# Two of layer 1's modulation vectors summed by VectorE, with wider evacuations, fewer squares and no chunk loop

## The edit

- Vectors 7 and 8 are no longer 16 matmul units each. GpSimd loads their slabs in halves of 128x1024 into `ada[:, 0]`; VectorE multiplies each by the conditioning value of its partition and adds it to `fold`, once for each conditioning (128 steps in all, one to four in a half pair, from chunk 0's `down` to chunk 3's second `down` pair). TensorE then sums the partitions with a column of ones, two short units for each vector.
- Vector 6 keeps its 16 units, one in each half pair of chunk 1, with its slabs in `ada[:, 1]` and a new tile `thin`. The room comes from a smaller scratch for DMA descriptors (16 to 8 KB).
- PSUM is one tensor, and the copy, the sum, the squared ReLU and its split take two banks in one instruction.
- Squares of the residual and their sums are formed in the last chunk alone, where a norm reads them.
- The `down` loop is written out.

```diff
-WIDE_VECTORS = (5, 6, 7, 8, 11)
+WIDE_VECTORS = (5, 11)
+THIN_VECTOR = 6
+FOLDED = (7, 8)
+FOLD_LOADS = 2 * KT
+DMA_SCRATCH = 8192
...
+    ring = [ada[:, 0], ada[:, 1], ring_q[:, 0], ring_q[:, 1], thin[:, :]]
+    fold_in = ada[:, 0].rearrange("p (h n) -> p h n", h=2)
+    fold = ring_q
...
-            with eng.Fori(0, DOWN - closing) as i:
-                pair("down", m + UP + i, i, c, None, False)
             if closing:
-                pair("down", m + UP + DOWN - 1, DOWN - 1, c, None, final)
+                stage("clear", c)
+            for i in range(DOWN):
+                pair("down", m + UP + i, i, c, None, final and closing and i == DOWN - 1)
...
+    def squares_kept(kind, c):
+        return kind == "out" or c == CHUNKS - 1
...
+            def fold_load(load):
+                n, at_half = divmod(load, FOLD_LOADS)
+                k, h = divmod(at_half, 2)
+                if load < 2:
+                    pool.wait_ge(ada_used, used_before(THIN_VECTOR))
+                else:
+                    pool.wait_ge(folded, S * (load - 1))
+                pool.dma_start(fold_in[:, h, :], w_ada(FOLDED[n])[:, k, h * (D // 2):(h + 1) * (D // 2)])\
+                    .then_inc(fold_landed[h], 16)
...
+            def fold_sum(v, s):
+                pe.wait_ge(pick_set, 1 + S)
+                pe.wait_ge(folded, FOLD_STEPS * (FOLDED.index(v) + 1))
+                for q in range(4):
+                    mm = pe.matmul(ada_ps[32 * q:32 * q + 32, :], pick[:, s, :], fold[:, s, q * 512:(q + 1) * 512],
+                                   start=(s == 0), stop=(s == S - 1))
...
 # ScalarE
-                    for j in range(2):
-                        after(act, bank_freed, 4 * n + 2 * g + j - 1 - sums_left_out(l, kind))
-                        act.activation(tmp[:, j, :], pb[2 * g + j][:, TOK:2 * TOK], ACT.Copy).then_inc(tmp_ready, 1)
+                    after(act, bank_freed, 4 * n + 2 * g - sums_left_out(l, kind))
+                    act.activation(tmp[:, :, :], psum[:, 2 * g:2 * g + 2, TOK:2 * TOK], ACT.Copy).then_inc(tmp_ready, 2)
...
 # VectorE, in a half pair
                         for o in range(4 * g + 3, 4 * g + 7):
                             if not (last and o >= 8 or o == 3 and follows_norm(kind, i, c)):
                                 split_lo(n, o)
+                            if l == 0 and (o - 4 * g - 3) // S < len(FOLD_AT.get((c, kind, i, g), ())):
+                                fold_step(FOLD_AT[c, kind, i, g][(o - 4 * g - 3) // S], (o - 4 * g - 3) % S)
...
+                def fold_step(load, s):
+                    n, at_half = divmod(load, FOLD_LOADS)
+                    k, h = divmod(at_half, 2)
+                    cols = slice(h * (D // 2), (h + 1) * (D // 2))
+                    if s == 0:
+                        dve.wait_ge(fold_landed[h], 16 * (load // 2 + 1))
...
+                    else:
+                        dve.wait_ge(folded, S * (load - 2) + s + 1)
+                        dve.scalar_tensor_tensor(fold[:, s, cols], fold_in[:, h, :], cT[:, k, s:s + 1],
+                                                 fold[:, s, cols], ALU.mult, ALU.add).then_inc(folded, 1)
+
+                def both_summed(kind, n, g, l=l):
+                    done = 4 * n + 2 * g + 2 - sums_left_out(l, kind)
+                    dve.wait_ge(tmp_ready, done)
+                    dve.tensor_tensor(tsum[:, :, :], psum[:, 2 * g:2 * g + 2, 0:TOK], tmp[:, :, :], ALU.add)\
+                       .then_inc(bank_freed, 2)
...
+def fold_plan():
+    plan, first = {}, 0
+    for c in range(CHUNKS):
+        for kind in ("up", "down"):
+            for half in range(2 * UP):
+                i, g = divmod(half, 2)
+                loads = 1 + (kind == "down" and c < CHUNKS - 1 and g == 0)
+                if kind == "up" and (c == 0 or c == 2 and half < 2):
+                    loads = 2 * g * (c == 2)
+                if kind == "down" and c == CHUNKS - 1 and i > 1:
+                    loads = 0
+                if loads:
+                    plan[c, kind, i, g] = range(first, first + loads)
+                first += loads
...
+FOLD_SUMS = {(2, "up", 0, 0): FOLDED[0], (3, "down", 2, 0): FOLDED[1]}
```

More of the change, by code:

```diff
@@ L66 @@
 FIRST_ORDER = (0, 1, 2, 4, 3, 5)
-WIDE_VECTORS = (5, 6, 7, 8, 11)
+WIDE_VECTORS = (5, 11)
+THIN_VECTOR = 6
+FOLDED = (7, 8)
+FOLD_LOADS = 2 * KT
+FOLD_STEPS = FOLD_LOADS * S
+DMA_SCRATCH = 8192
 QUARTERS = 4
@@ L114, in build @@
 def build(nc, t):
-    at = [16640]
+    at = [DMA_SCRATCH + 256]
     def place(name, shape, dt, offset=None):
@@ L123, in place @@
         return nc.alloc_sbuf_tensor_at(name, list(shape), dt, offset=offset)
+    thin = place("thin", [P, D], f32)
     xT = place("xT", [P, KT, TOK], f32)
@@ L151, in build @@
     cT = place("cT", [P, KT, 32], f32)
+    craw_at = at[0]
     craw = place("craw", [P, S, KT], f32)
@@ L197, in build @@
     xsq = place("xsq", [P, S, D], f32, hs_at + 16384)
-    pb = [nc.alloc_psum_tensor(f"bank{n}", [P, 512], f32) for n in range(8)]
+    psum = nc.alloc_psum_tensor("bank", [P, 8, 512], f32)
+    pb = [psum[:, n, :] for n in range(8)]
     ada_ps, mod_ps = pb[4], pb[4][:, 0:32]
@@ L218, in build @@
     pre_landed = [sem(f"pre_landed{n}") for n in range(PRE_SLOTS)]
-    ada_landed = [sem(f"ada_landed{n}") for n in range(4)]
+    ada_landed = [sem(f"ada_landed{n}") for n in range(5)]
+    fold_landed = [sem(f"fold_landed{n}") for n in range(2)]
+    folded, pick_set = sem("folded"), sem("pick_set")
     hi_ready = sem("hi_ready")
@@ L273, in walk @@
             for i in range(UP):
-                pair("up", m + i, i, c, a + 20 + 4 * c + i if first or c == 0 else None, False)
-            stage("clear", c)
+                pair("up", m + i, i, c, a + 20 + i if c == 0 else None, False)
             closing = c == CHUNKS - 1
-            with eng.Fori(0, DOWN - closing) as i:
-                pair("down", m + UP + i, i, c, None, False)
             if closing:
-                pair("down", m + UP + DOWN - 1, DOWN - 1, c, None, final)
+                stage("clear", c)
+            for i in range(DOWN):
+                pair("down", m + UP + i, i, c, None, final and closing and i == DOWN - 1)
     def mixer_vector(layer):
@@ L321, in unit_slot, with units_of, used_before, slot_uses @@
     def unit_slot(v, k):
+        if v == THIN_VECTOR:
+            return (1, 4)[k % 2]
         return (k + 2 * (v == WIDE_VECTORS[0])) % 4 if v in WIDE_VECTORS else k % 2
+    def units_of(v):
+        return S if v in FOLDED else KT
+    def used_before(v):
+        return sum(units_of(w) for w in range(v))
+    def slot_uses(v, k):
+        return [(w, j) for w in range(PRE_JOBS // 4, v + 1) if w not in FOLDED for j in range(KT if w < v else k)
+                if unit_slot(w, j) == unit_slot(v, k)]
     def slot_freed(v, k):
-        before = [KT * w + j + 1 for w in range(PRE_JOBS // 4, v + 1) for j in range(KT if w < v else k)
-                  if unit_slot(w, j) == unit_slot(v, k)]
-        return before[-1] if before else 4 * PRE_JOBS - 1 + k
+        if not slot_uses(v, k):
+            return 4 * PRE_JOBS - 1 + k
+        w, j = slot_uses(v, k)[-1]
+        return used_before(w) + j + 1
     def units_landed(v, k):
[L335 to L348, removed]
+        return len(slot_uses(v, k)) + 1
+    def units_inside(l, kind, i, a, c, g):
+        if a is not None and kind == "out":
+            return [(a // 4, 4 * (a % 4) + 2 * g + u) for u in range(2)]
+        if a is not None and g == 1:
+            return [(a // 4, 4 * i + u) for u in range(2 if follows_norm(kind, i, c) else 0, 4)]
+        if l == 0 and c == 1:
+            return [(THIN_VECTOR, half_of(kind, i, g))]
+        if l == 0 and (c, kind, i, g) in FOLD_SUMS:
+            return [(FOLD_SUMS[c, kind, i, g], s) for s in range(S)]
+        return []
+    def vector_closed(l, kind, i, a, c):
+        last = [units_inside(l, kind, i, a, c, g) for g in range(2)]
+        return next((v for units in last for v, k in units if k == units_of(v) - 1), None)
     def vectors_done(layer, vector):
@@ L373, in res_tiles, with norm_before, squared_tiles, closes_norm @@
         return layer * RES_LAYER + KT * (c + 1)
+    def norm_before(layer, c):
+        return 2 * layer + (c >= 0)
     def ssq_base(layer, c):
-        return (layer * (1 + CHUNKS) + c + 1) * (1 + KT) - 2 * (2 * layer + (c >= 0))
+        return norm_before(layer, c) * (KT - 1)
+    def squared_tiles(layer, c):
+        return norm_before(layer, c) * KT
     def sums_left_out(layer, kind):
         return 2 * (2 * layer + (kind in ("up", "down"))) + 4 * OPEN_PAIRS
-    def closes_norm(kind, i, g):
-        return g == 1 and isinstance(i, int) and (kind == "out" and i == OUT - 1 or kind == "down" and i == DOWN - 1)
+    def squares_kept(kind, c):
+        return kind == "out" or c == CHUNKS - 1
+    def closes_norm(kind, i, c, g):
+        return g == 1 and squares_kept(kind, c) and i == (OUT if kind == "out" else DOWN) - 1 and kind != "up"
```

(144 more changed lines are left out.)

8 lines of the change are left out of this document (3 added, 5 removed).

## What the kernel has to compute

```python
D_MODEL, DEPTH, D_FF = 2048, 2, 4 * 2048

for l in range(DEPTH):
    mod_ctx = (silu(c_ctx) @ w_ada[l] + b_ada[l])[None, None, :]   # w_ada[l]: 2048 x 12288
    mod_lat = (silu(c) @ w_ada[l] + b_ada[l])[:, None, :]
    ...
def trunk_layer(x, mod, lp, ...):
    shift1, scale1, gate1, shift2, scale2, gate2 = split(mod, 6)
    h = rms_norm(x, g_attn) * (1 + scale1) + shift1
    proj = h @ w_in                                # then conv, global and windowed attention
    ...
    x = x + gate1 * (concat([y_conv, y_g, y_w]) @ w_out)
    h2 = rms_norm(x, g_mlp) * (1 + scale2) + shift2
    x = x + gate2 * (square(relu(h2 @ w_mlp1)) @ w_mlp2)
```

## The kernel as it stood

| | |
|---|---|
| median of 3 runs | 2276.07 us (2275.89 to 2277.03) |
| span of the profiled execution | 2273.1 us |
| TensorE busy | 2221.1 us (98%) |
| VectorE busy | 1448.4 us (64%) |
| ScalarE busy | 1140.3 us (50%) |
| GpSimd busy | 95.6 us (4%) |

### One profiled run, no edit

How to read it: one execution, slowest core, us unless ns; L and a number is a source line. 1 busy time by engine, 2 the same in 40 slices (tenths; PEclk the granted TensorE clock), 3 DMA queues, 4 the chain that set the end, 5 groups by cost and what they waited for, 6 DMA issues and landing times. The chain is left out here.

```text
span 2273.1 us, 36235 instructions
## 1 busy us (share of the span) xinstructions
PE 2221.1 (98%) x13534; PEld 1828.8 (80%) x13534; DVE 1448.4 (64%) x2481; ACT 1140.3 (50%) x1890; POOL 95.6 (4%) x185
## 2 busy tenths in 40 slices
PE   6899999999999999999999999999999999999998
PEld 3577777778877887887787777887788888888887
DVE  2377765755655665565567876676566666666665
ACT  2255664644544444454456466665445545445444
POOL 1000100000000000000000000000000000000000
PEclk8899999999999999999999999999999999999999
DMA  9998878887588578758756877667756556656653
GB/s 377 406 365 304 298 275 316 310 319 260 185 306 323 186 246 309 259 185 305 276 186 239 309 290 282 225 203 260 255 187 187 186 185 186 188 184 200 190 186 106
DMA packets 398512, 570.70 MB, mean 251 GB/s; under 512 B 10232, under 2 KB 356464, under 8 KB 377648
## 3 DMA queue, kind: packets, MB, share of 16 engines
q1 hardware_dynamic: 372368, 398.77, 53.4%
q0 software_dynamic: 23712, 168.08, 18.6%
q10 hardware_dynamic: 2304, 2.10, 0.3%
HBM read 565.76 MB, written 3.15 MB: 250 GB/s over the span
## 5 line engine op out<-in xcount | busy, mean ns | idle before, releaser
L1219 DVE TENSOR_TENSOR lo<-raw,hi 128x1024 fp32r<-128x1024 f32 x688 | 824.7, 1223 | 428.1 <-ACT hi L889 427.0
L889 ACT ACTIVATE hi<-raw 128x1024 fp32r<-128x1024 f32 x688 | 709.7, 1054 | 449.4 <-PE bank L646 308.1
L643 PE MATMUL bank<-act,hi 128*128 128x512 f32 x2304 | 724.7, 396 | 1.2 <-DVE tsum L1426 1.2
L643 PE MATMUL bank<-hs,hi 128*128 128x512 f32 x2048 | 647.0, 397 | 0.2
L646 PEld LDWEIGHTS bank<-act,lo 128*128 128x128 f32 x2304 | 432.8, 188 | 102.3
L646 PEld LDWEIGHTS bank<-hs,lo 128*128 128x128 f32 x2048 | 384.7, 188 | 91.0
L646 PE MATMUL bank<-act,lo 128*128 128x256 f32 x2304 | 452.6, 278 | 0.0
L646 PE MATMUL bank<-hs,lo 128*128 128x256 f32 x2048 | 402.4, 278 | 0.0
L643 PEld LDWEIGHTS bank<-act,hi 128*128 128x128 f32 x2304 | 350.7, 189 | 5.6 <-issue 3.4
L643 PEld LDWEIGHTS bank<-hs,hi 128*128 128x128 f32 x2048 | 311.5, 189 | 20.8 <-issue 20.2
L981 ACT ACTIVATE tmp<-bank 128x256 f32<-128x256 f32 x328 | 108.0, 381 | 357.9 <-PE bank L646 294.3
(11 more groups left out here) (179 smaller groups left out, 1360.0 us busy)
## 6 DMA issues: line engine op xcount, KB each, us to landing
raw<-in_w_mlp SPq DMA_DIRECT2D x256, 1024.0 KB, 6.2
ada<-in_w_ada POOLq DMA_DIRECT2D x120, 1024.0 KB, 7.5
raw<-in_w_in SPq DMA_DIRECT2D x56, 1024.0 KB, 5.9
ring_q<-in_w_ada POOLq DMA_DIRECT2D x40, 1024.0 KB, 11.5
raw<-in_w_out SPq DMA_DIRECT2D x32, 1024.0 KB, 5.5
pre_a<-in_w_ada SPq DMA_DIRECT2D x32, 512.0 KB, 10.8
pre_q<-in_w_ada SPq DMA_DIRECT2D x16, 512.0 KB, 10.6
ada<-in_w_ada SPq DMA_DIRECT2D x16, 512.0 KB, 10.6
```

What stands on the lines that cost most here:

```text
L643: pe.matmul(pb[2 * g + j][:, :], hi[:, h, k, j * P:(j + 1) * P], acts[:, k_, :], start=(k_ == 0), stop=False)
L889: act.activation(hi[:, o % 4, :, :], raw_chunk(n, o, s, sub), ACT.Copy).then_inc(hi_ready, 1)
L1219: dve.tensor_tensor(lo[:, o % 4, :, :], raw_chunk(n, o, s, sub), hi[:, o % 4, :, :].bitcast(f32), ALU.subtract).then_inc(lo_ready, 1)
```

## Forecast, written ahead of the run

TensorE was taken to bound layer 0's MLP, so only removed TensorE work counts: 28 units x 0.915 = 25.6 us less, with no stall and nothing from the other parts, giving 2251 us, between 2245 and 2262.

## On the chip

Faster: a run takes 1.0% less time than it did.

The kernel with the change takes 2254.36 us (median of 4 runs, 2254.09 to 2254.80) against 2276.55 us for the kernel before beside it: a ratio of 0.990 with a 95% interval of 0.9888 to 0.9912, 22.2 us less. The forecast was 2251 us, 2245 to 2262.

What follows compares the result with a forecast made beforehand.

Steps and rivals of the forecast that it cites:

- TensorE alone sets the time of this stretch: Layer 0's MLP: TensorE busy all 50 of 50 us, VectorE 34.33, so only removed TensorE work shortens it.
- VectorE has room: Layer 0's MLP: VectorE fits the 128 multiply-adds; a four-step half overruns by under 1 us, with no TensorE stall.
- the estimate of 1.26 us for a step: VectorE's 128x1024 multiply-add in layer 0's MLP: about 1.26 us, from 479 ns plus 768 x 1.016.
- about 21 of the 22.3 us of a `down` pair: VectorE's work per layer 0 `down` pair: 15.3 us plus 7.6 for six steps, less about 2 us saved.
- The way to the other side: Layer 0's MLP: steps of 2.0 us overfill VectorE, losing about 40 us, kernel near 2290 us; chance of slower 0.09.
- wider evacuations, fewer squares and the written-out loop move nothing: Layer 0's MLP: wider evacuations and the missing loop move nothing on TensorE's path; fewer squares only relieve VectorE.
- the price of the units: TensorE in layer 0's MLP: each modulation unit costs 0.915 us, read from two units between 640.87 and 642.70.
- 28 units fewer at 0.915 us: TensorE in layer 0's MLP: vectors 7 and 8 go from 32 units to 4 short ones, saving 25.6 us.
- vector 6's 16 units taken as unchanged: TensorE in layer 0's MLP: vector 6 keeps its 16 units, so the forecast counts no saving or loss for it.

## Looking back

### Why the prediction was right, and where its sum was off

The main cause of the 22.2 us is TensorE time that went away in the MLP of layer 0, where TensorE sets the time: this stretch went from 785.34 to 762.33 us with TensorE busy for all but 2 us, and the rest of the kernel did not gain. With vectors 6, 7 and 8 put back as units on TensorE, four in a row, and the other parts of the change kept, the kernel took 2275.1 us (0.9985 to 1.0004 of the kernel before), and its stretch was 784.31 us. So folding two vectors on VectorE, with vector 6's units spread out beside it, is worth 22.0 us net there, and everything else 1.0.

**That TensorE alone sets the time of this stretch** was right. VectorE went from 483.51 to 591.40 us of work in it, and with its new steps cut to 32 of 1024 columns, which leaves out most of vectors 7 and 8 (473.27 us of work), the stretch stayed at 762.33 us.

**That VectorE has room** was right, and the estimate of 1.26 us for a step was near the 1.279 us measured. A half of a `down` pair with four steps fills VectorE (11.11 us between its first splits, with a half of 11.15 us), the next half has two steps and gives back, and the run with the steps cut short shows that they made TensorE lose nothing. The forecast put VectorE at about 21 of the 22.3 us of a `down` pair; in two such stretches one after the other it worked 21.2 and 19.8 us (925.60 to 947.90 and 947.00 to 969.30 us). The way to the other side, a slower kernel by steps of 2.0 us, did not come.

**That wider evacuations, fewer squares and the written-out loop move nothing** was right but for 1.0 us. A sum over two banks took 690 ns where two single ones took 2 x 421, which saves VectorE 0.15 us each time; VectorE and ScalarE were not what TensorE waited for. The Trainium skill, page "VectorE: DVE Perf Modes", section "The TRN2 errata — SBUF-src ops pay a fixed extra latency per instruction", says that operations from SBUF pay a fixed extra latency for each instruction; these two durations agree with a fixed part, though this sum also reads PSUM.

**What was mis-sized is the price of the units.** The forecast was 28 units fewer at 0.915 us, 25.6 us, with vector 6's 16 units taken as unchanged. They were not unchanged in price. Before, they stood four in a row, 3.76 us for four; now one stands in each half, 1.19 us for each. Worked out with the measured prices, vectors 6, 7 and 8 cost 12 x 3.76 = 45.1 us before, and after the change 16 x 1.19 + 2 x 2.07 = 23.2 us: 21.9 us less, against 22.0 measured. (The 2.07 us for two units in a row are a pair of 24.37 us with them, less 22.30 without.) Spreading vector 6 thus gave back 16 x (1.19 - 0.94) = 4.0 us of the gain; the other deviations are small and nearly cancel (a unit in a group of four costs 0.94 and not 0.915 us, which adds 0.7 us to the gain, and the short units of the folded vectors come in groups of two, which takes 0.4 us). With vector 6's units put two and two, and their loads with them, but nothing else altered, the stretch fell from 762.33 to 760.04 us and the kernel took 2250.5 us.

The prices of one, two and four units (1.19, 2.07, 3.76) come to about 0.86 us for each unit and 0.33 us for each group, that is for going into the units and out again. The units run as matmuls of 128x32 in four column strips, the weights around them as 128x128. The Trainium skill, page "TensorEngine Tiling (Array Packing)", section "Key Properties", says that a change of tiling mode drains TensorE; the 0.33 us agree with a drain at each entry and exit. That the drain and not something else is the cause was not tried apart here; that each group costs something of its own is what the pairing of the units showed.

The forecast took its price inside one group, from the start of the third unit to the next weight matmul (0.915 us for each of the last two), and gave it to every unit, wherever it stands. So a group had no cost of its own in the sum, and the change made more groups: 12 before (vectors 6 to 8), 18 after.

### What to carry to other kernels

Where one engine is busy without a break, price a piece of work by the distance between the same marks with it and without it, its entry and exit included, and not by the distance between two pieces in a row. When work of another shape must stand between large matmuls, keep it in groups, as large as the buffers allow: spread out evenly, it cost TensorE 0.33 us here at every group. Work can go to an engine that is 62% busy, as VectorE was in this stretch (483.51 of 785.34 us), if it fits in between what TensorE needs from that engine; check the fullest half, not the mean.

### What the runs showed of the hardware

The opening, up to the second norm of layer 0, does not take the same time in each execution of nearly the same code: 421.15 us before, 423.77 in the change, and 422.36 with vectors 6, 7 and 8 put back on TensorE ("folding undone" below), 420.40 with them put back but the 8 KB scratch and the moved tiles kept ("small scratch"), 421.02 with vector 6's units in pairs, and 422.32 with VectorE's steps cut short. In the change TensorE had waited 2.22 us for a load of `w_ada` that was awaited 0.88 us in the kernel before, just ahead of 113.5 us, and then ran a while at the lower of its two clock levels. The windows of both traces from 110 to 130 us, before and after (the third figure from the end is the mean granted clock; 1.00 is 2.4 GHz, 0.50 is 1.2 GHz):

```profile
110.00:130.00 20.00, 18.39 (x151) 13.60 (x147) 11.95 (x26) 10.16 (x17) 2.12 (x4) 1.00 1.06 401
```

```profile
110.00:130.00 20.00, 17.07 (x117) 13.51 (x110) 11.60 (x26) 10.25 (x17) 1.59 (x3) 0.83 1.05 398
```

Both executions reach the turn of the last opening vector at the same time, 115.31 and 115.21 us; at the first matmuls of the mixers they stand at 133.01 and 135.66, and the 2.6 us stay from there on. The other four traces fall in with this. The wait ahead of 114 us was 2.23 us with the folding undone and 2.21 us with the steps cut short, and in both the clock fell within 3 us after it; it was 0.72 us with the small scratch and 0.90 us with vector 6 in pairs, and in both the clock stayed at 1.00. The first two have later marks than the last two. The windows from 116 to 120 us, in the change, with the folding undone, and with the small scratch besides:

```profile
116.00:120.00 4.00, 4.00 (x19) 4.00 (x20) 3.26 (x14) 2.32 (x8) 0.00 (x0) 0.50 1.04 419
116.00:120.00 4.00, 4.00 (x23) 4.00 (x23) 3.51 (x15) 2.58 (x9) 0.00 (x0) 0.57 1.02 412
116.00:120.00 4.00, 4.00 (x35) 4.00 (x35) 3.27 (x14) 2.34 (x8) 0.00 (x0) 1.00 1.08 424
```

So in all six traces the longer wait goes with the lower clock and with the later mark. Neither the scratch nor the moved tiles bring this about: the run with them and without the folding was the earliest, and the run without either had the long wait. That the wait lowered the clock is still argued from the order in six traces, as no run altered the wait by itself. The wait itself cost nothing: in the change TensorE came to the unit ahead of it 1.4 us earlier (110.17 against 111.60 us), and the load let it go on at the same time (113.43 against 113.53). Why it came earlier stays open. Such a shift adds to the measured time of any of these kernels, and differences of 2 us can be trusted here only stage by stage.
